# A hybrid decoder layer on eight cores: light weight blocks loaded in pairs behind the dense front

## The edit

The six places 3 to 8 become three pairs, and the places 0 to 2 singles. From position 21 to 164 a light block and its neighbour in the slot are loaded together into the next pair, at the place in the order of the first of the two, even where a split block stands between them; a light block without a neighbour in its slot (each of the pool map's and of the last two branches') takes a pair of places by itself. Split blocks are loaded one by one into the three singles. A pair's load waits until both blocks that held its places are used. In the dense part light blocks go singly round the six places. From position 165 on the units go round `w_more`'s two pairs, the three pairs and the places 0 and 1. The total of places, 9 and 4, is the same, as is TensorE's order of work.

```diff
--- before.py
+++ after.py
@@ -55,7 +55,8 @@
 PB = R + POOL_BUF
 PU = PB - 1 + POOL_BUF + 1
 BLOCK = 2048
-SLOT = 2 * BLOCK + 128
+UNIT = 2
+SLOT = UNIT * BLOCK + 128
 STEP = 1024
 WIDE = 512
 RING = 9
@@ -85,7 +86,6 @@
     ("branch", 1), ("z", 5), ("gate", 5), ("z", 6), ("gate", 6), ("z", 7), ("branch", 2))
 BARE = 2
 DENSE = 6
-STATE_BEHIND = 32
 BEHIND_GROUPS = (*(("poolw", r) for r in range(4)), ("gate", 7), ("branch", 3), ("branch", 4))
 
 
@@ -93,7 +93,7 @@
     per_slot = SLOT // cols
     for q in range(-(-k_tiles * cols // BLOCK)):
         PARTS.append(("slab", len(SLABS), q))
-        WHERE.append((len(SLOTS) + q // 2, q % 2))
+        WHERE.append((len(SLOTS) + q // UNIT, q % UNIT))
     SLOTS.extend(("slab", len(SLABS), p) for p in range(-(-k_tiles // per_slot)))
     SLABS.append((kind, i, k_tiles, cols))
 
@@ -155,43 +155,57 @@
 FIRST_STEP.append(N_STEPS)
 
 
-PAIRED = BLOCKS.index(_plain)
-while PAIRED % RING:
-    PAIRED += 2
-SPARE = 2
-PAIRS = [RING + 2 * u for u in range(SPARE)] + [2 * u for u in range(RING // 2)]
-SPLIT_END = 1 + max(s for s, (what, n, _) in enumerate(STEPS) if what == "slab" and SLABS[n][0] == "z" and SLABS[n][1] in SPLIT_ORDER)
-PLACE, LOADS, FREE, _holds, _pair = {}, [], [], {}, 0
-_at = 0
+SPARE = 4
+SPLIT_END = 1 + max(s for s, (what, n, _) in enumerate(STEPS) if what == "slab" and n in [m for m, (kind, i, _, _) in enumerate(SLABS) if kind == "z" and i in SPLIT_ORDER])
+PLACE, LOADS, FREE, LOADED_BY, _holds = {}, [], [], {}, {}
+
+
+def _load(blocks, place, by_step=False):
+
+    free = 0
+    for n, at in enumerate(blocks):
+        PLACE[at] = place + n
+        free = max(free, _holds.get(place + n, SPLIT_END if place >= RING else 0))
+    for n, at in enumerate(blocks):
+        _holds[place + n] = FIRST_STEP[at + 1]
+        for h in range(FIRST_STEP[at + 1] - FIRST_STEP[at]):
+            if by_step:
+                LOADS.append((at, h, min(STEP, columns(BLOCKS[at]) - h * STEP)))
+                FREE.append(free)
+            elif n == 0 and h == 0:
+                LOADS.append((at, 0, sum(columns(BLOCKS[a]) for a in blocks)))
+                FREE.append(free)
+            LOADED_BY[FIRST_STEP[at] + h] = len(LOADS) - 1
+
+
+JOINED = BLOCKS.index(_plain)
+SINGLES, DOUBLES = (0, 1, 2), (3, 5, 7)
+_singles = _halves = _doubles = 0
+for _at in range(JOINED):
+    if _at in PLACE:
+        continue
+    if PARTS[BLOCKS[_at]][0] == "dt" or BLOCKS[_at] in _split:
+        _load([_at], SINGLES[_singles % len(SINGLES)])
+        _singles += 1
+    elif _at < 1 + BARE + 3 * DENSE:
+        _load([_at], DOUBLES[0] + _halves % (2 * len(DOUBLES)))
+        _halves += 1
+    else:
+        _slot, _part = WHERE[BLOCKS[_at]]
+        _both = [_at] + [a for a in range(_at + 1, JOINED) if WHERE[BLOCKS[a]] == (_slot, _part + 1)]
+        _load(_both, DOUBLES[_doubles % len(DOUBLES)])
+        _doubles += 1
+UNITS = [RING + k for k in range(0, SPARE, UNIT)] + [*DOUBLES, SINGLES[0]]
+_at, _turn = JOINED, 0
 while _at < len(BLOCKS):
-    _b = BLOCKS[_at]
-    if _at < PAIRED:
-        PLACE[_at] = _at % RING
-        _parts = [(_at, 0, columns(_b))]
-        _next = _at + 1
-    else:
-        assert WHERE[_b][1] == 0
-        PLACE[_at] = PAIRS[_pair % len(PAIRS)]
-        _pair += 1
-        _next = _at + 1
-        _parts = [(_at, 0, columns(_b))]
-        if _next < len(BLOCKS) and WHERE[BLOCKS[_next]] == (WHERE[_b][0], 1):
-            PLACE[_next] = PLACE[_at] + 1
-            _next += 1
-            if _next < len(BLOCKS) - 1:
-                _parts = [(_at, 0, columns(_b) + columns(BLOCKS[_at + 1]))]
-            else:
-                _parts = [(_at, 0, columns(_b)), (_at + 1, 0, columns(BLOCKS[_at + 1]))]
-        if _next == len(BLOCKS):
-            _parts = [(_at, h, min(STEP, columns(_b) - h * STEP)) for h in range(N_STEPS - FIRST_STEP[_at])]
-    for _part in _parts:
-        LOADS.append(_part)
-        FREE.append(max([_holds.get(PLACE[_at], SPLIT_END if PLACE[_at] >= RING else 0)]
-                        + [_holds.get(PLACE[a], 0) for a in range(_at, _next)]))
-    for a in range(_at, _next):
-        _holds[PLACE[a]] = FIRST_STEP[a + 1]
-    _at = _next
-LOAD_OF = [max(n for n, (at, first, _) in enumerate(LOADS) if at < a or at == a and first <= h) for a, h in STEP_AT]
+    _group = [a for a in range(_at, min(_at + UNIT, len(BLOCKS))) if WHERE[BLOCKS[a]][0] == WHERE[BLOCKS[_at]][0]]
+    _place = UNITS[_turn % len(UNITS)]
+    _turn += 1
+    _small = 1 if _group[-1] == len(BLOCKS) - 1 else UNIT
+    for _k in range(0, len(_group), _small):
+        _load(_group[_k:_k + _small], _place + _k, _group[_k] == len(BLOCKS) - 1)
+    _at += len(_group)
+LOAD_OF = [LOADED_BY[s] for s in range(N_STEPS)]
 
 
 def signal_of(load):
@@ -236,6 +250,7 @@
     ROUND_AT.setdefault(max(_s - _lead, SPLIT_STEPS[max(_k - HIGHS, 0)] + 1), []).append(_s)
 
 
+STATE_BEHIND = next(n for n, (at, _, _) in enumerate(LOADS) if at >= 32)
 FFN_ROWS_BEHIND = LOAD_OF[LAST["slab", SLAB_OF["out", 0]]] + 6
 
 
...
```

More of the change, by code:

```diff
@@ L436, in bass_hybrid_layer @@
         at_pack = place[0]
-        more = sb("w_more", [4 * SPARE, STEP])
+        more = sb("w_more", [2 * SPARE, STEP])
         end = place[0]
@@ L524, in bass_hybrid_layer @@
         y_sums = ssd[:, 0:GT * Q].rearrange("p (t c) -> p t c", c=Q)
-        raw_in = [sem(f"raw_in{i}") for i in range(2 * (RING + 2 * SPARE))]
+        raw_in = [sem(f"raw_in{i}") for i in range(2 * (RING + SPARE))]
         hi_ready, lo_dve, lo_pool, used = sem("hi_ready"), sem("lo_dve"), sem("lo_pool"), sem("used")
@@ L629, in load @@
                     sp.wait_ge(used, FREE[n])
-                slot, half = WHERE[BLOCKS[at]]
-                begin = half * BLOCK + first * STEP
+                slot, part = WHERE[BLOCKS[at]]
+                begin = part * BLOCK + first * STEP
                 place_at = 2 * PLACE[at] + first
```

## The computation

```python
proj = x @ w_in                                  # z | x, B, C | dt | pool input | gates
z, xbc, dt_raw, pool_in, gate_raw = split(proj)
xbc = silu(causal_dwconv(xbc)); xs, bm, cm = split(xbc)
y = ssd_scan(xs, softplus(dt_raw + dt_bias), a, bm, cm, s0) + d_skip * xs
y_a = gated_rmsnorm(y, z, norm_w) @ w_br
y_b = pool_mix(pool_in, s_pool, start_pos, w_pool, pool_scale)   # a 512x512 map per group
g_a, g_b = split(sigmoid(gate_raw + b_gate))
x1 = layer_norm(ALPHA * x + (g_a * y_a + g_b * y_b) @ w_out)
h = causal_dwconv(x1 @ w_up); hg, hv = split(h)
x2 = layer_norm(ALPHA * x1 + (silu(hg) * hv) @ w_down)
```

## The kernel as it stood

| | us |
|---|---|
| median of 3 runs | 1002.5 (1002.08 to 1002.61) |
| the profiled execution | 999.88 |
| its span, slowest core (7) | 998.0 |
| spans of the cores | 993.6 to 998.0 |
| TensorE matmul busy | 848.6 (85%) |
| SyncE's loads waiting for matmuls (L634) | 618.1 + 237.1 + 0.2 |

### Profiler output for the unedited kernel

One profiled execution on the slowest core, in us unless ns is written; L12 is line 12 of the kernel. 1 busy time (PEld: TensorE's weight loads), 2 busy tenths in 40 slices (PEclk: granted clock), 3 DMA queues, 4 the chain that ended last, 5 costly groups with the idle time before them and its releaser, 6 DMA issues.

```text
span 998.0 us, 13622 instructions; the slowest of 8 cores (993.6 to 998.0 us)
## 1 busy us (share of the span) xinstructions
PE 848.6 (85%) x5638; PEld 442.2 (44%) x5638; DVE 294.6 (30%) x594; ACT 241.7 (24%) x378; POOL 284.0 (28%) x440
## 2 busy tenths in 40 slices
PE   8899999999999999999989669676667677666675
PEld 6667666666666666666653222121112121211111
DVE  4651545454544164545444130000000000000012
ACT  4233444344424252445331011000000000000000
POOL 2235252625352425252502011322222222200001
PEclk9899999999999999999999988989998989999997
DMA  9999999999999999999999999999999999999997
GB/s 273 341 342 338 329 345 340 336 337 341 337 331 328 343 341 334 341 342 334 327 321 345 341 343 337 342 344 345 345 342 345 345 338 344 342 341 343 344 339 291
DMA packets 38013, 335.85 MB, mean 337 GB/s; under 512 B 4224, under 2 KB 5312, under 8 KB 6976
## 3 DMA queue, kind: packets, MB, share of 16 engines
q1 hardware_dynamic: 37664, 333.92, 98.1%
q10 hardware_dynamic: 288, 1.06, 0.4%
HBM read 329.90 MB, written 5.06 MB: 336 GB/s over the span
## 4 chain that ended last, share of the span: by engine, by line
PE 55%; DMA 40%; DVE 3%; SPq 1%; issue 1%; ACT 0%; ACTq 0%; DVEq 0%
DMA w_raw<-in_weights 40%; PE acc L727 27%; PE grp L738 8%; PE grp L739 7%; PE grp L740 7%; PE turned L759 2%; PE ssd L846 1%; PE ssd L816 1%; PE ssd L836 1%; DVE x L1129 1%; PE ssd L783 0%; SPq L634 0%; DVE w_low L1043 0%; DVE dt_steps L1073 0%; PE ssd L801 0%
## 5 line engine op out<-in xcount | busy, mean ns | idle before, releaser
L738 PE MATMUL grp<-x_pack,w_high 128*128 128x258 f32 x640 | 186.6, 292 | 2.7 <-DVE w_low L1043 2.7
L739 PE MATMUL grp<-x_pack,w_high 128*128 128x258 f32 x640 | 182.7, 286 | 0.0
L740 PE MATMUL grp<-x_pack,w_low 128*128 128x258 f32 x640 | 181.0, 283 | 0.0
L1364 POOL TENSOR_TENSOR w_low<-w_raw,w_high 128x384 fp32r<-128x384 f32 x81 | 108.6, 1349 | 230.9 <-ACT w_high L894 230.9
L727 PE MATMUL acc<-w_raw,x 128*36 128x512 f32 (+1 forms) x480 | 126.8, 669 | 55.2 <-DMA w_raw<-in_weights 50.8
L727 PE MATMUL acc<-w_raw,x_back 128*50 128x512 f32 x704 | 164.0, 600 | 0.0
L738 PEld LDWEIGHTS grp<-x_pack,w_high 128*128 128x128 f32 x640 | 121.2, 189 | 30.4 <-issue 24.4
L740 PEld LDWEIGHTS grp<-x_pack,w_low 128*128 128x128 f32 x640 | 122.9, 192 | 0.0
L739 PEld LDWEIGHTS grp<-x_pack,w_high 128*128 128x128 f32 x640 | 122.0, 191 | 0.0
L894 ACT ACTIVATE w_high<-w_raw 128x1024 fp32r<-128x1024 f32 x81 | 85.3, 1066 | 133.5 <-PE grp L740 87.8
L1043 DVE TENSOR_TENSOR w_low<-w_raw,w_high 128x640 fp32r<-128x640 f32 x81 | 74.7, 932 | 91.0 <-ACT w_high L894 90.2
(11 more groups left out here) (216 smaller groups left out, 789.8 us busy)
## 6 DMA issues: line engine op xcount, KB each, us to landing
w_raw<-in_weights SPq DMA_DIRECT2D x172, 1024.0 KB, 12.7
w_raw<-in_weights SPq DMA_DIRECT2D x43, 2048.0 KB, 31.9
w_more<-in_weights SPq DMA_DIRECT2D x24, 2048.0 KB, 31.6
w_raw<-in_weights SPq DMA_DIRECT2D x3, 768.0 KB, 30.6
state_s<-in_state SPq DMA_DIRECT2D x1, 2048.0 KB, 18.1
out_ssm_p<-state_p SPq DMA_DIRECT2D x1, 2048.0 KB, 32.1
out_ssm_s<-state_s SPq DMA_DIRECT2D x1, 2048.0 KB, 33.2
x_raw<-in_x ACTq DMA_DIRECT2D x2, 516.0 KB, 9.2
```

The costliest lines, as they stand in the source:

```text
L738: pe.matmul(out, whi[:, SPLITS[s] % HIGHS, c], x_pack[:, k, 0, :], start=first, stop=False)
L739: pe.matmul(out, whi[:, SPLITS[s] % HIGHS, c], x_pack[:, k, 1, :], start=False, stop=False)
L740: ins = pe.matmul(out, wlo[:, place_of(s), c], x_pack[:, k, 0, :], start=False, stop=last)
L1364: pool.tensor_tensor(wlo[:, place_of(s), part], raw[:, place_of(s), part], whi[:, SPLITS[s] % HIGHS, part].bitcast(F32), ALU.subtract).the ...
```

## On the chip

| | before | after |
|---|---|---|
| median, us | 1002.6 (1002.1 to 1005.2, 5 runs) | 1045.5 (1044.2 to 1047.8, 5 runs) |
| span of the profiled run, slowest core | 998.0 (core 7) | 1043.7 (core 4) |
| spans of the cores | 993.6 to 998.0 | 1023.8 to 1043.7 |

The account below looks back on a forecast made before the run. TensorE was taken to bound the front and loads the part from 600 us on; 1002.5 us before, plus 6 for DMA idling at the front's end and 0.5 for TensorE stalls, gave 1009 us, range 1001 to 1015.

Parts of the forecast that it names:

- A microsecond in which the DMA engines stand idle anywhere is a microsecond at the end: Whole kernel: TensorE and loads share the limit, loads pacing from 600 us on, so DMA idle time is never won back.
- In the front TensorE is full, so faster loads bring nothing: Front: TensorE busy 99.66 of 100 us, so faster loads gain nothing unless TensorE has waited for them.
- A pair waits for both its predecessors, so loads stand 10 to 12 steps ahead instead of 16: Paired loads: the change shortens the lead from 16 steps to 10 to 12; no us given for the front.
- four landed blocks: Before the change: of nine places about four blocks are in flight, leaving some four landed ahead of TensorE.
- The pool map's fourth block waits for the first to be used; the DMA engines idle about 6 us: Front's end: only three blocks ahead; idle about 3 us, plus 1 for the light block and about 2 to restart.
- 6 us: Front's end: loss from DMA idling, also counted as some 2 blocks fewer loaded or issued, at 3.1 us a block.
- 0 to 3 us: 500 to 540 us: TensorE stalls that nine places covered and three do not; 0.5 us entered in the sum.
- Pairs raise the rate from 336 to 341: Where pairs run: GB/s up at most 1.5% of some 450 us, or 6 us, which can only become a longer lead.
- the forecast's way to a faster kernel: Front paced by loads: pairs' rate shortens it by 5 us, thin places cost only 2, giving 999.5 us; faster given 0.2.

## Afterwards

### Why the prediction was wrong: pairs thin the loads in the front too, and the end costs more than one gap

The forecast was 1009 us, in 1001 to 1015; the time was 1045.5. The direction and one mechanism held, and a whole term was missing.

The main cause. With pairs of light blocks, a load waits until the later of two blocks has been used, and as SyncE's queue is in order, every load behind it waits too. The DMA engines, which before were never idle, then run dry between bunches (2 MB, 1 MB, 2 MB, 1 MB issued within 4 us, then nothing for 11), the blocks land late, and TensorE waits for them at other moments. Where the front ends, three pairs of places carry sixteen blocks, and most of these have no neighbour to be loaded with, so that they fill one place of a pair. The bytes are the same; the mean rate over the span fell from 337 to 322 GB/s. With each block loaded alone and all nine places used at the end, and nothing else of the change undone, the kernel took 1002.4 us, 1.0016 of before on the same chip.

"A microsecond in which the DMA engines stand idle anywhere is a microsecond at the end": this held in that nothing came back. Behind step 360 (of 621) the kernel before takes 405.6 us in the mean of the cores, the changed one 408.6, and the variants on other chips 406.6 to 412.0.

"In the front TensorE is full, so faster loads bring nothing": held as far as it went. The front takes 406.5 us on all eight cores before, and 406.5 again with the pairs taken apart.

"A pair waits for both its predecessors, so loads stand 10 to 12 steps ahead instead of 16": seen, and then given no price. This is the step that failed. The traces bear out the distance (the pairs were issued 10 to 14 steps ahead of their use, the split blocks 11 to 16, all of them 16 before), but the sum has nothing for it in the front, as if four landed blocks were slack enough. It cost 15.6 us in the mean of the cores (422.1 instead of 406.5) and 20.5 on the slowest. Three things were missed. First, the lead counts from the load's place in the queue, not from its own wait: the place of a split block (40 of the front's 149 blocks, with 48 matmuls each where a light one has 4) was free 6.3 us in the median, and up to 26 on the slowest core, before its load left the queue. It is the long waits that cost, for with the pairs taken apart the median is the same 6.3 us and the maximum 8.8, and the front is at full pace. With loads put in the order in which their places come free, the front took 413.0 us in one kernel and 415.5 in another, so this is 7 to 9 of the 15.6. Second, the lead is not slack for TensorE alone. ScalarE, VectorE and GpSimd need a split block some steps earlier; ScalarE waited 165 us for landings instead of 45, and as it takes its work in order, a late block also held back the scan's output, for which TensorE then waited. Third, an evenly spaced lead and a bunched one are not the same: the kernel before cut to seven places, thus 12 steps ahead throughout, lost 6 us in all, 1.5 of them in the front, and had a DMA share of 1.00 throughout it.

"The pool map's fourth block waits for the first to be used; the DMA engines idle about 6 us": the mechanism and this one gap came as forecast (third landed at 524.1 us, fourth issued at 529.4, its first packet at 531.7; 6.0 to 7.5 us by core), but as the term for the whole end it was mis-sized. "6 us" plus "0 to 3 us" for stalls of TensorE became 19.3 us in the mean from step 296 to 360 with the pairs taken apart and the end left as changed, and 0 when the end was mended as well. The forecast counted one gap. It left out that the last split blocks' matmuls and those of the scan run on while only three blocks may be loaded (share 0.57 in 500 to 525 us with the pairs taken apart), that the lead the kernel had gathered up to then is part of what is lost (the first block behind the front landed 17.8 us ahead of its use before and 11.0 after, on the slowest cores), and that a ring of three single megabytes didn't keep the engines busy: each landed 5.1 to 8.8 us after its issue, at a share of 0.80.

"Pairs raise the rate from 336 to 341": no trace shows it in the front. In windows of the changed kernel where the DMA share is 0.99 to 1.00, it moved 326 to 340 GB/s (windows of 25 us on the slowest core), the kernel before 336. So the forecast's way to a faster kernel had nothing to stand on there.

How the parts share the loss. Up to step 360 the changed kernel is 35.2 us behind the kernel before, in the mean of the cores. With only the pairs taken apart (and with them the long waits in the queue) 19.9 us are left, with only the order of the loads mended 29.5, with only the end mended 29.7, with order and end mended and the pairs kept 22.4, and with the pairs apart and the end mended nothing. So the parts overlap and don't add up. The pairs are the largest, as 22.4 of the 35.2 us stay as long as they do. Mending the end wins 20.2 us once the pairs are apart, but 5.6 to 7.1 while they are kept; then the loads already reach the end late. The device times, as ratios to the kernel before on the same chip, go the same way: nothing mended 1.0418, only the order 1.029, only the end 1.0286, only the pairs 1.0165, order and end 1.0164, pairs and end 1.0016. They come from different chips, on which the kernel before took 1000 to 1012 us, and may be off by about a percent against each other. The kernel before was traced on one chip only.

With each pair's wait kept but its two megabytes loaded apart, the front took 421.9 us and the kernel 1045.1: the size of the load as such cost nothing that these runs can show.

On the landing of a pair the Trainium skill, DMA: Bandwidth & Descriptors, in the section on why a DMA increments its semaphore by 16, says that only the full 16 means that all data has landed, so that no part of a 2 MB load can be used early. The run with the megabytes loaded apart agrees: light loads landed 9.4 us ahead of their use instead of 5.6; yet the time stayed as it was.

What stays open: of what pairs cost by themselves, how much is the lead of 10 to 12 steps and how much the bunching. A kernel with six evenly used places would tell; it wasn't tried.

### What to carry to other kernels

In a ring that is fed by one in-order queue, the lead of a load is counted from the latest wait ahead of it in the queue, not from its own; write down for each load the step that releases the queue and the step that uses it, take the minimum, and price every step lost there before pricing anything else. Merging loads makes places come free later and in bunches; here, with a ring of nine, it won nothing and cost most of the loss. And where units are of unequal size, look at how many are in flight at the change from one kind to the next: here, with blocks that had no neighbour, six of nine places stood empty (the three singles and one of each pair) just where TensorE had no more heavy work to hide behind.

The Trainium skill's Perfetto Trace Analysis, under Optimization Strategy, reads gaps that repeat on the engine that should be saturated as a possible sign of too little SBUF for the next tile. Here the trace agrees in the gaps (TensorE busy 91.80 and 97.52 us of 100, the DMA engines' share 0.94 and 0.95), with one addition: the memory was the same 9 MB as before, and what was short was its release.

### What the runs showed of the hardware

A core's loads can for a moment go well beyond the rate of the kernel before. In slices of 2.5 us between 500 and 600 us the changed kernel reaches 426 GB/s twice on core 4 and 439 twice on core 5, the kernel before 374 at most on core 7. Core 5's fast slices (525 to 535 us of its own time) fall about where core 4 moves nothing (525 to 530), but the traces don't show whether the cores' times start together, and so not who makes room for whom. The Trainium skill's HBM Reference, under Specifications (TRN2), says that two cores share one memory domain, with about 358 GB/s for each while both stream and about 425 for one that streams alone; the trace agrees, as far as single slices can show it: 337 to 338 in the mean of each core before, when all stream, and 426 to 439 in the slices named. It may also be why the cores drift apart once they have holes: their spans differ by 4.4 us before and by 19.9 after. That was not tested.

A load's time to landing went with what was in flight: 5.1 to 8.8 us for a single megabyte in the ring of three (2.2 MB in flight in the mean of 550 to 575 us on core 4), 12.7 in the median before (3.6 to 4.2 MB in 100 to 500 us, by core), and 31.6 for 2 MB behind the front (11 MB). With 3.5 to 3.8 MB in flight, in the kernel before cut to seven places, the DMA share was 1.00 in the front; the changed kernel had 4.5 MB and more there in the mean, in bunches, and shares of 0.94 to 0.98.
